# An encoder layer on eight cores: dealing out the filling work by a running target, regrouping the attention steps, and loading weights in another way

**Profiler page.** How to read it: one execution, slowest core, us unless ns; L and a number is a source line. 1 busy time by engine, 2 the same in 40 slices (tenths; PEclk the granted TensorE clock), 3 DMA queues, 4 the chain that set the end, 5 groups by cost and what they waited for, 6 DMA issues and landing times.

```text
span 2330.2 us, 44712 instructions; the slowest of 8 cores (2318.2 to 2330.2 us)
## 1 busy us (share of the span) xinstructions
PE 2120.2 (91%) x16405; PEld 1126.0 (48%) x16405; DVE 1040.4 (45%) x2018; ACT 1181.7 (51%) x2212; POOL 195.6 (8%) x277
## 2 busy tenths in 40 slices
PE   0999999999889899999894879999999999999998
PEld 0455555555555555555552434444444444444444
DVE  0455555554455655545643444333333333333332
ACT  0566666566877788888883732232323232322222
POOL 1122222222111101000000000000000000000000
PEclk9999999999999999999996989999999999999999
DMA  9322222221455434432155641302020212121201
GB/s 165 102 98 91 85 92 81 89 92 51 79 100 101 98 77 85 98 92 65 56 121 121 151 116 55 100 10 100 11 99 24 86 36 74 37 73 37 68 19 55
DMA packets 101921, 185.68 MB, mean 80 GB/s; under 512 B 42625, under 2 KB 63442, under 8 KB 99282
## 3 DMA queue, kind: packets, MB, share of 16 engines
q1 hardware_dynamic: 62882, 140.84, 18.1%
q0 software_dynamic: 38832, 41.98, 12.5%
HBM read 164.28 MB, written 60.49 MB: 96 GB/s over the span
## 4 chain that ended last, share of the span: by engine, by line
PE 84%; DMA 7%; DVE 4%; issue 2%; ACT 2%; another core or an unknown queue 0%; SPq 0%; DVEq 0%; POOL 0%; ACTq 0%; POOLq 0%
PE ps L943 20%; PE ps L930 19%; PE ps L707 15%; PE ps L910 10%; PE ps L961 6%; PE ps L826 5%; DMA s_gs_in<-gsub 2%; DMA x1s<-s_xre 1%; DMA s_qT<-qs 1%; DMA s_xre<-xp 1%; PE ps L859 1%; PE ps L698 1%; PE ps L725 1%; DMA s_oc<-gsc 1%; PE ps L690 1%
## 5 line engine op out<-in xcount | busy, mean ns | idle before, releaser
L982 ACT ACTIVATE s_PT<-ps,s_k_btab 128x1024 bf16<-128x1024 f32 (+1 forms) x544 | 572.0, 1086 | 178.5 <-PE ps L961 148.2
L930 PE MATMUL ps<-s_fT,s_Wup 128*128 128x512 bf16 (+1 forms) x2304 | 456.7, 360 | 17.3 <-DVE s_fT L1474 12.7
L943 PE MATMUL ps<-s_Wdn,s_upT 128*128 128x512 bf16 (+1 forms) x2112 | 460.9, 379 | 0.0
L707 PE MATMUL ps<-s_Win,s_hT 128*128 128x512 bf16 (+1 forms) x1584 | 376.0, 381 | 0.0
L910 PE MATMUL ps<-s_KV,s_PT 128*128 128x130 bf16 x4224 | 347.8, 227 | 30.9 <-DVE s_accS L1421 30.9
L930 PEld LDWEIGHTS ps<-s_fT,s_Wup 128*128 128x128 bf16 x2304 | 209.0, 98 | 260.7 <-issue 22.6
L910 PEld LDWEIGHTS ps<-s_KV,s_PT 128*128 128x128 bf16 x4224 | 257.4, 100 | 139.6 <-issue 133.4
L943 PEld LDWEIGHTS ps<-s_Wdn,s_upT 128*128 128x128 bf16 (+1 forms) x2112 | 206.4, 98 | 243.1
L1134 ACT ACTIVATE s_rst<-ps 128x512 f32<-128x512 f32 (+1 forms) x288 | 158.4, 555 | 310.5 <-PE ps L930 305.0
L1486 DVE TENSOR_TENSOR s_upT<-s_rst 128x512 bf16<-128x512 f32 (+1 forms) x288 | 183.0, 640 | 267.1 <-ACT s_rst L1134 266.9
L961 PE MATMUL ps<-s_qT,s_KV 64*128 64x256 bf16 (+1 forms) x2176 | 216.6, 278 | 39.0 <-DMA s_qT<-qs 28.3
(11 more groups left out here) (183 smaller groups left out, 1932.5 us busy)
## 6 DMA issues: line engine op xcount, KB each, us to landing
s_xin<-xp SPq DMA_DIRECT2D x32, 512.0 KB, 4.4
s_x1r<-x1s SPq DMA_DIRECT2D x32, 512.0 KB, 4.7
s_xres<-x1s SPq DMA_DIRECT2D x32, 512.0 KB, 4.7
yp<-s_yf SPq DMA_DIRECT2D x32, 512.0 KB, 3.0
s_xre<-xp SPq DMA_DIRECT2D x19, 512.0 KB, 3.8
x1s<-s_xre SPq DMA_DIRECT2D x19, 512.0 KB, 4.6
kp<-s_kf SPq DMA_DIRECT2D x32, 256.0 KB, 3.1
vp<-s_vf SPq DMA_DIRECT2D x32, 256.0 KB, 2.1
```

What stands on the lines that cost most here:

```text
L707: ins = pe.matmul(bank[b][0:nt, 0:c1 - c0], lhsT=hT[o % 2][:, kc, 0:nt], rhs=win(kc, c0, c1), start=kc == 0, stop=kc == 7, skip_group_chec ...
L930: ins = pe.matmul(bank[b][:, 0:ntk], lhsT=Wup[:, kc, c_ * 128:(c_ + 1) * 128], rhs=fT[gp % 2][:, kc, 0:ntk], start=kc == 0, stop=kc == 7, ...
L943: ins = pe.matmul(bank[b][0:nt, :], lhsT=upT[:, c_, kk * 128:kk * 128 + nt], rhs=Wdn[c_ // 8][:, c_ % 8, n * 512:(n + 1) * 512], start=c_ ...
L982: act.activation(out=PT[n % NPT][:, :, 0:w], in_=ps[:, 2 + 2 * sl:4 + 2 * sl, 0:w], func=AF.Exp, bias=C["btab"][:, bi:bi + 1])._wait_ge(S[ ...
```

**Old kernel.**

| | before |
|---|---|
| time, median of 3 runs | 2355.06 us (2335.13 to 2673.07) |
| profiled execution: its time / span of its slowest core | 2332.05 us / 2330.2 us |
| spans of the 8 cores | 2318.2 to 2330.2 us |
| busy: TensorE, ScalarE, VectorE, GpSimd | 2120.2, 1181.7, 1040.4, 195.6 us |
| chain that ended last | TensorE 84%, DMA 7%, VectorE 4%, ScalarE 2% |
| casting DMA queue | 41.98 MB written, 12.5% of the 16 engines' time |

**Task.**

```python
def layer_forward(x, S0, past_k, past_v, start, lam_init, ...):
    h = rms(x, g_pre_mix)
    z = h @ w_in                                   # 1024 -> 3088 columns
    q_g, k_g, v_g, r_g, a_g, q_d, k_d, v_d = jnp.split(z, SPLITS, axis=-1)
    gate = jax.nn.log_sigmoid(a_g @ w_gate_up + b_gate) / GLA_TAU
    S_new, o_g = gla_scan(S0, qg, kg, vg, gg)      # gated linear attention, chunks of 64
    o_g = rms(o_g, g_gla_out) * jax.nn.silu(rg)
    # differential attention, 4 heads, chunk-causal, ALiBi
    p = softmax(s1 + bias) - lam * softmax(s2 + bias)
    o_d = rms(p @ v, g_subln) * (1.0 - lam_init)
    x = x + rms(concat([o_g, o_d]) @ w_out, g_post_mix)
    f = rms(x, g_pre_ffn)
    f = jnp.square(jax.nn.relu(f @ w_ff_up)) @ w_ff_down   # 1024 -> 4096 -> 1024
    return x + rms(f, g_post_ffn), kd, vd, S_new
```

**Change tried.**

1. The groups of queries come in the order 0, 8, 7, 9, 6, ..., 14, 1, 15 in place of 7, 8, 6, 9, ..., 0, 15.
2. The filling work was spread evenly within each half of a pair of groups. Now one running target (0.32 us of filling for each step) holds through the whole stage, with the jobs of a group (its two tiles of output projection and its share of the sample's units) open 9 steps after the group's last step. Work on the normalization for the MLP is placed at fixed steps of the last group.
3. The MLP weights were loaded by casting DMAs of 1 MB and 2 MB (counted as written), many at a time. Now they go in pieces of half that size (1 MB read), each at a step of its own in the attention stage; the last 6 pieces of w_ff_down go out during the first MLP group.
4. w_in is loaded in float32 by the queue of SyncE into a staging place, and cast by VectorE, ScalarE and GpSimd in shares of 7, 5 and 4 sixteenths. The small constants of the first tile are issued ahead of it.
5. The queries are projected transposed (weights as the stationary operand, 32 matmuls of 128 columns for each tile in place of 8 of 512), so their 4 transposes per tile are gone; the factor 0.125 moves from the queries to the keys, and the copy out of PSUM stays on ScalarE.

```diff
-GSEQ = [g for k in range(NG // 2) for g in (NG // 2 - 1 - k, NG // 2 + k)]
+GSEQ = [0] + [g for k in range(1, NG // 2) for g in (NG // 2 - 1 + k, NG // 2 - k)] + [NG - 1]
...
-UNITS = [3, 3, 3, 3, 2, 2, 0, 0]
+FILL = 0.32
+UNITS = [1, 1, 2, 1, 2, 1, 2, 2, 2, 2, 1]
...
+    for i, kind in enumerate(("T", "V", "R", "K2", "Q2", "V2")):
+        k = [e[0:2] for e in tl].index((kind, 0))
+        tl.insert(k, ("WL", i, 0, True, 0.0))
...
+    for gi in range(NG - 1):
+        p, q = TILES[2 * gi:2 * gi + 2]
+        w = tile_fill(p, q)
+        if sample:
+            n = UNITS[gi]
+            w = merge(w, [e for j in sample[:n] for e in j])
+            del sample[:n]
+        back.append((last_of[gi] + 9, place_rows(expand(w), p, q)))
+    back.append((end0 + 20, expand(back_events(0) + [("WC", 0)])))
...
+    for i, t in enumerate(ts):
+        at_step(end0 + 6 + 11 * i, ("FX", t))
+        at_step(end0 + 10 + 11 * i, ("FN", t))
+        at_step(end0 + 15 + 11 * i, ("FT", t))
+    for i, kc in enumerate((4, 5, 7)):
+        at_step(120 + 60 * i, ("WU", 2 * kc))
+        at_step(130 + 60 * i, ("WU", 2 * kc + 1))
+    for i in range(10):
+        at_step(end0 + 17 + 5 * i, ("WD", i))
...
+            target = FILL * (n - 8) + (GAP_FILL if gap else 0.0)
+            while done < target - 1e-6 and n >= hold:
+                if not cur:
+                    if back and back[0][0] <= n:
+                        cur = back.pop(0)[1]
+                    else:
+                        done = max(done, target - 0.6)
+                        break
+                ev = cur.pop(0)
+                done += ev[4]
+                tl.append(ev)
+                if ev[0] == "W0":
+                    hold = n + 2
+                if ev[0] == "SR":
+                    at_step(n + 10, ("GL", 0), ("SF", 0))
+                    at_step(n + 13, ("SG", 0))
+                    for j in range(8):
+                        at_step(n + 6 + 7 * j, ("WU", j))
+                    at_step(n + 62, ("WU", 12))
+                    at_step(n + 69, ("WU", 13))
...
+            elif kind == "Q2":
+                for h in range(4):
+                    for kc in range(8):
+                        ins = pe.matmul(bank[b][:, h * 128:h * 128 + nt], lhsT=win(kc, c0 + h * 128, c0 + (h + 1) * 128),
+                                        rhs=hT[o % 2][:, kc, 0:nt], start=kc == 0, stop=kc == 7, skip_group_check=True)
...
-                    pe.transpose(bkb[b][:, h, 0:nt], qd[0:nt, h * 128:(h + 1) * 128], ident[0:nt, 0:nt])
                     ins = pe.transpose(bkb[b][:, 4 + h, 0:nt], kb[0:nt, h * 128:(h + 1) * 128], ident[0:nt, 0:nt])
...
+    def cast_part(i, e):
+        n = 8 * (WGRP[i][1] - WGRP[i][0])
+        a, z = {"dve": (0, 7), "act": (7, 12), "pool": (12, 16)}[e]
...
-                    dve.tensor_scalar(qTst[o % 2][:, :, :], bkb[b][:, 0:4, :], 0.125, None, ALU.mult)
-                    dve.tensor_copy(KV[:, :, (o - 1) * 128:o * 128], bkb[b][:, 4:8, :]).then_inc(gfree[b], 1)
+                    dve.tensor_scalar(KV[:, :, (o - 1) * 128:o * 128], bkb[b][:, 4:8, :], 0.125, None,
+                                      ALU.mult).then_inc(gfree[b], 1)
...
-        for i, (g0, g1) in enumerate(WGRP):
-            pool.dma_start(out=Win[:, 8 * g0:8 * g1].rearrange("p (a n) -> p a n", a=2),
-                           in_=win_d[:, 8 * g0:8 * g1].rearrange("p (a n) -> p a n", a=2)).then_inc(S["win%d" % i], 16)
...
-                for kc in (range(6) if o == 0 else range(6, 8)):
-                    pool.dma_start(out=Wup[:, kc, :].rearrange("p (a n) -> p a n", a=2),
...
+                pool.dma_start(out=Wup[:, kc, half * 2048:(half + 1) * 2048],
+                               in_=wup_d[:, kc * 4096 + half * 2048:kc * 4096 + (half + 1) * 2048]).then_inc(S["wup%d" % kc], 16)
+            elif kind == "WD":
+                q, piece = o // 4, o % 4
+                pool.wait_ge(S["pv"], last_step(4 * (NG - 1) + q) + 1)
+                pool.dma_start(out=Wdn[q][:, 2 * piece:2 * piece + 2, :], in_=wdn_d[
...
+        def load_w(i):
+            g0, g1 = WGRP[i]
+            sp.dma_start(out=wst[i][:, :], in_=win_d[:, 8 * g0:8 * g1]).then_inc(S["wl%d" % i], 16)
         load_x(0)
...
+        for nm in [nm for grp in CONST_GROUPS[0:3] for nm in grp]:
+            load_const(nm)
+        load_w(0)
         load_x(1)
+        for nm in CONST_GROUPS[3] + CONST_GROUPS[4]:
+            load_const(nm)
+        for i in range(1, 5):
+            load_w(i)
...
+        sp.wait_ge(S["win0"], 3)
+        load_w(5)
```

More of the change, by code:

```diff
@@ L177, in back_events, with sample_jobs @@
     return [("W0", o), ("W1", o), ("W2", o), ("WB", o)]
[L180 to L183, removed]
+def sample_jobs():
+    jobs = []
+    for m in range(16):
+        ev = [("SK1", m), ("SK2", m)]
         if m > 0:
             ev.append(("SP", m - 1))
-        ev.append(("SS", m))
-        ev.append(("SX", m))
-    return ev
+        jobs.append(ev + [("SS", m), ("SX", m)])
+    jobs.append([("SP", 15), ("SSN", 0), ("SXN", 0)] + [("SPN", b) for b in range(4)] + [("SE", 0), ("SR", 0)])
+    return jobs
 def cost(ev):
@@ L293, in timeline, with at_step @@
     late = []
[L294 to L305, removed]
+    last_of = {}
+    for n, s_ in enumerate(steps):
+        last_of[s_[0]] = n
+    end0 = last_of[NG - 2] + 1
+    back = []
+    sample = sample_jobs()
+    for gi in range(NG - 1):
[6 more added lines that the diff above has]
+        back.append((last_of[gi] + 9, place_rows(expand(w), p, q)))
+    assert not sample
+    back.append((end0 + 20, expand(back_events(0) + [("WC", 0)])))
+    timed = {}
+    def at_step(n, *evs):
+        timed.setdefault(n, []).extend(expand(list(evs)))
+    for i, e in enumerate(("KV", "U", "F", "O")):
+        at_step(i, (e, NT))
+    at_step(4, ("OR", NT))
+    at_step(5, ("OB", NT), ("BG", 0))
+    ts = ffn_tiles(0)
+    at_step(end0, ("LF", 0))
+    for i, t in enumerate(ts):
[7 more added lines that the diff above has]
+        at_step(end0 + 17 + 5 * i, ("WD", i))
+    done = 0.0
+    hold = 0
+    cur = []
+    if True:
+        for i, n in enumerate(range(len(steps))):
             gi, h, m, g = steps[n]
@@ L335, in timeline @@
             late = [d for d in late if d[1] > 0]
[L336 to L342, removed]
+            tl.extend(timed.get(n, []))
+            target = FILL * (n - 8) + (GAP_FILL if gap else 0.0)
[18 more added lines that the diff above has]
+                    at_step(n + 69, ("WU", 13))
+            done += sum(e[4] for e in timed.get(n, []) if e[0] == "FT")
             if gap:
                 value()
+    assert max(timed) < len(steps)
+    tl += cur
+    for _, w in back:
+        tl += w
     tl += [(d[0][0], d[0][1], 0, True, 0.0) for d in sorted(late, key=lambda d: d[1])]
@@ L357, in timeline @@
                 ev += fin.get(c, [])
+                if c % 2 == 1 and c < 13:
+                    ev.append(("WD", 10 + c // 2))
         for k in range(max(len(tiles), len(nxt))):
@@ L401 @@
     ["c%d" % i for i in range(len(CONST_GROUPS))]
-    + ["win%d" % k for k in range(6)] + ["wout", "gu", "lamin", "sgl"]
+    + ["win%d" % k for k in range(6)] + ["wl%d" % k for k in range(6)] + ["wout", "gu", "lamin", "sgl"]
     + ["xin0", "xin1", "ss", "ln", "rs", "xn", "L", "Eg", "Eg1", "Sg", "G2", "kb", "qkh", "qkh_d", "SU", "Sb0", "osq",
@@ L580, in build_program @@
     HB = 2 * (T + NT * VW)
+    wst = [None] * 6
+    cur[0] = kv0
+    for i in range(4):
+        wst[i] = at("wst%d" % i, [128, 8 * (WGRP[i][1] - WGRP[i][0])], F32)
+    wst[4] = at("wst4", [128, 4096], F32, where=w0)
+    wst[5] = at("wst5", [128, 4096], F32, where=kv0)
     cur[0] = base
@@ L699, in pe_prog @@
                                     start=kc == 0, stop=kc == 7, skip_group_check=True)
+                full(ins, b)
+            elif kind == "Q2":
+                nt = ntok(o)
+                c0 = PROJ[kind][0]
+                if o == 0:
+                    pe.wait_ge(S["win%d" % WSEM[kind]], 3)
+                for h in range(4):
+                    for kc in range(8):
+                        ins = pe.matmul(bank[b][:, h * 128:h * 128 + nt], lhsT=win(kc, c0 + h * 128, c0 + (h + 1) * 128),
+                                        rhs=hT[o % 2][:, kc, 0:nt], start=kc == 0, stop=kc == 7, skip_group_check=True)
                 full(ins, b)
@@ L844, in pe_prog @@
                     freed(pe, ("KV", 0))
+                    freed(pe, ("Q2", 0))
                 for kt in range(4):
@@ L994, in act_prog @@
             st = stat[o % 4]
-            if kind == "XA":
+            if kind == "WL":
+                out, in_ = cast_part(o, "act")
+                act.copy(out=out, in_=in_)._wait_ge(S["wl%d" % o], 16).then_inc(S["win%d" % o], 1)
+            elif kind == "XA":
                 if o >= 2:
@@ L1031, in act_prog @@
                 act.copy(out=vg[o % 2][0:nt, :], in_=bank[b][0:nt, :])._wait_ge(gfull[b], c + 1).then_inc(gfree[b], 1)
```

(57 more changed lines are left out.)

61 lines of the change are left out of this document (27 added, 34 removed).

**Effect.** The kernel now needs 3.8% less time.

The changed kernel took 2251.08 us (median of 5 runs, 2244.68 to 2510.78) against 2335.13 us for the kernel before (median of 5, 2332.83 to 2673.07); the ratio is 0.9617, with a 95% interval of 0.9575 to 0.9658. The long runs on both sides are a state of the chip in which the cores of one die show a lower clock; ratios are taken without them. The profiled execution took 2247.16 us, its slowest core spans 2245.6 us.

A forecast was written before the change was run, and what follows sets the result against it. TensorE was taken to set the time in every stage. From 2332 us, less 28 (start), 40 (idle time), 8 (clock) and 5 (fill), plus 13 (query projection), came 2264 us, between 2225 and 2312.

The forecast's parts named there:

- the start: Kernel start: with constants and first weight group ahead, tile 0 is through near 53 us, not 81: 28 us less.
- the even fill: Attention stage: the even fill and the regrouped steps were to be worth 5 us more.
- a loss: Transposed query projection: 32 matmuls of 128 columns take 2.6 us a tile, so 33 tiles lose 13 us.
- the attention and its turn to the MLP: Attention's end and fill: 40 us of idle time, 8 us from the clock and 5 us from the fill gained.
- Loads of 1 MB, spaced, should take that wait away: Turn to the MLP: spaced weight loads remove the 27.1 us query-load wait and some smaller ones, 40 us of idle time.
- The idle time at the turn: From 1200 to 1400 us TensorE is idle for 62 us; 40 us of it was to go.
- The clock behind the wait: Turn from attention to MLP: granted clock of 0.82 to 0.85, from which 8 us were to be gained.
- The stated way to lose: Query projection: a tile's 32 weight loads not hidden, 5.2 us a tile, 97 us in all; 2348 us. Slower: 0.05.

**Why the prediction was right, and where it was not.**

The time was forecast as 2264 us and came out at 2251 us, faster as forecast, by 84 us in place of 68. The terms were less good than the sum: the start was taken too large, the even fill far too small, a loss was forecast that did not come, and these errors partly cancelled. Start and query projection together were forecast at 15 us and gave 18.5 us; the attention and its turn to the MLP at 53 us, and gave 66.9 us. So the nearness of the sum is in part luck.

**The main cause** is in the attention stage, which fell from 801.6 to 734.7 us, 66.9 of the 84.6 us. It is the new way of dealing out the filling work, by a running target, in the new order of groups. With the new order alone on the old kernel the stage took 790.2 us; with order and new dealing, and the MLP weights still loaded in one burst, it took 735.0 us; the new list of weight loads on top gave 734.7 us. Added in this sequence, 11 us belong to the order, 55 us to the dealing, 0.3 us to the list of loads. In another sequence the shares would differ: the list of loads alone took 21 us off the old kernel's stage, mostly the same wait for the queries. The running target without the new order was not measured, and what came with it (when jobs open, where the MLP's normalization stands) was not parted from it.

The 55 us are two things. About 20 us are the wait for the last group's queries: the new dealing finishes the sample's attention 23 steps earlier, so the burst of weight loads starts at step 413 and no longer at 436, and is nearly through when the queries are loaded at step 471. The other 35 us lie in the groups early in the stage, above all where the old dealing with the new order gave 0.7 us of filling a step and the new one 0.3. That they come from filling that is even is supported by two runs, but not parted into its shares: raising the target from 0.32 to 0.45 us a step, so that the filling came in lumps, brought the ratio to the kernel before from 0.9617 to 0.9734, 27 us lost; leaving out the two free steps behind a tile's transposes brought it to 0.9686, 16 us lost, mainly as waits for VectorE's copy of the transposed tile, 28.0 against 16.4 us.

**"Loads of 1 MB, spaced, should take that wait away": the wait went, but not by this.** The wait of 27.1 us was read rightly as a query load caught behind a burst. The step that failed is that the spacing of the loads is what takes it away. The loads were not spaced: the changed kernel issued eight pieces, which its list puts 7 steps apart, within 4.3 us, because nothing made GpSimd wait for the steps. And with the whole burst of 8.4 MB put back, the changed kernel took 2245.3 us and had no wait for queries. On the old kernel the new list alone did take the wait away (2307.9 us, 26.5 us faster), where six of its pieces had gone out 290 us or more ahead, two went out later, and the burst was half as big.

What counts is the time from the burst to the moment at which TensorE wants the queries. In the kernel before and with the new order alone TensorE had them 62 us after the first load of the burst was issued; it was ready for them 35 us after it in the one, and waited for 27.1 us, and 43 us after it in the other, and waited for 19.5 us. In the changed kernel with the burst put back the queries were loaded only 61 us after the burst began, landed within 6.2 us, and nothing waited.

The idle time at the turn, over the last 166 us of the attention, fell from 53.3 to 22.4 us, 31 us where 40 were forecast. The clock behind the wait went with it: in the stretch from 1240 to 1260 us of the kernel before TensorE was busy for 1.9 of 20 us, and the granted clock was 0.50, the lower of its two levels; the last 166 us of the attention now show 0.94 against 0.84. What this is worth in time, forecast as 8 us, no run shows by itself.

```profile
1240.00:1260.00 20.00, 1.92 (x14) 0.86 (x14) 1.75 (x5) 2.51 (x4) 0.00 (x0) 0.50 0.87 191
```

The Trainium skill, "TensorE: Matmul & The Clock Gate", § Part 1: The HAM clock gate, says that the engine drops to half its clock when idle and comes back when busy; the trace agrees, with 0.50 in that stretch and 1.00 from 1280 to 1300 us, when TensorE was busy for 18.6 of 20 us.

**"The even fill and the regrouped steps are worth 5 us": this term was the worst.** Beside the 27.0 us of the group in which the queries were waited for, the attention gained 40 us. The prediction looked at the turn to the MLP, with the longest wait of the stage, and took most of the other idle time as fixed. But the stage had 115 us idle, of which one wait explains 27; the other 88 us were some sixty waits, none over 7.5 us, 69 us of them for VectorE, above all for the copies of the accumulators (30.9 us, 20 waits) and of the transposed tiles (23.9 us, 14 waits). In the changed kernel these are 16.9 and 16.4 us. The attention's idle time apart from the wait for queries fell from 87 to 59 us: a third of the kernel's gain of 84.6 us lay in short waits. Another 11 us are busy time of TensorE, which no run explains; the granted clock of the stage rose from 0.94 to 0.96.

**"Tile 0 will be through near 53 us instead of near 81 us, 28 us less."** It was 61.7 us instead of 77.7 us (the 81 us was read too late), 16 us less, and 18.5 us at the first exponential. The rate of 334 GB/s was near (316 GB/s between 10 and 57 us), but the loads had to wait for the constants, and the last weight group was there only at 56 us, cast at 58 us, so that tile 0 ran at the pace of the loads. That TensorE did not begin before 62 us in the kernel before was not for want of weights: it waited for constants queued behind them. With the constants ahead and the casting loads kept, it began at 13.3 us, and tile 0 was through at 63.4 us. The plain float32 loads with casts on three engines are worth under 2 us there; at the first exponential the difference is 6.4 us, of which the rest stays open. From 2 to 52 us of the kernel before the casting queue wrote 7.49 MB of bfloat16, so it read 14.98 MB of float32; with 1.07 MB of plain loads that makes 321 GB/s read, no less than the 316 GB/s with float32 loads.

The Trainium skill, "DMA: Bandwidth & Descriptors", § Where 436 GB/s comes from, gives about 358 GB/s as the HBM limit of one core (a stack's 716 GB/s over its two cores), which binds transfers from HBM to SBUF; both rates here lie under it, which fits loads that are bound by what is read, though no run here tests it.

**"33 tiles lose 13 us" by the transposed query projection: nothing was lost.** A matmul of 128 columns was priced at 0.082 us, taken from the attention's value product; it measured 0.061 us in runs of 32. That makes 1.96 us for 32, and 8 of 512 columns take 1.95 us. The value product goes in short runs between other work: at 900 to 906 us of the kernel before, at a granted clock of 1.00, 6 matmuls take 0.51 us and 8 take 0.63 us, so by these two each further one costs some 0.06 us and a run some 0.15 us by itself. Its mean is a price for short runs, not for a run of 32. With four transposes a tile saved, the front stage behind tile 0 fell from 487.1 to 484.6 us. The stated way to lose, weight loads that are not hidden, did not occur (its price, at 5.2 in place of 2.2 us for 33 tiles, is 99 us, not 97).

The MLP was forecast unchanged by silence, and was: 963.8 and 964.6 us. Near its start TensorE waits once for gate outputs, 8.6 us before and 11.4 us after; this is still to be had.

**What to carry to other kernels.**

Where one engine is fed by a main chain and by filling work, look at the sum of the short waits beside the longest one: deal the filling out evenly by a target over all steps, and leave steps free between a transpose and the product that needs its copy. A load that a later step needs must stand well behind a burst of big loads: here it cost nothing when it came 61 us after the start of a burst of 8.4 MB, and 27.1 us when it came 32 us after. A place in a list of events spaces loads only if the engine that issues them waits for something at that place; see in the trace when they really went out. At a kernel's start send the small constants first; whether the weights were cast by the DMA or by the engines made under 2 us for the first tile here.

**What the runs showed of the hardware.**

The cast on GpSimd took nearly twice as long when VectorE cast at the same time. The timeline of the changed kernel, GpSimd and then VectorE:

```profile
28.17 1.90 POOL L1606 CAST s_Win<-s_wst 128x1024 bf16<-128x1024 f32 x1 [7.97 <-DMA s_wst<-win]
...
42.78 1.03 POOL L1606 CAST s_Win<-s_wst 128x1024 bf16<-128x1024 f32 x1
```

```profile
28.07 1.09 DVE L1247 CAST s_Win<-s_wst 128x1792 bf16<-128x1792 f32 x1 [8.46 <-DMA s_wst<-win]
...
40.58 1.07 DVE L1247 CAST s_Win<-s_wst 128x1792 bf16<-128x1792 f32 x1
```

At 28 us both begin together, and GpSimd takes 1.90 us; at 42.78 us VectorE's cast has been over for 1.1 us, and the same cast takes 1.03 us, though VectorE is at work on smaller pieces (64 partitions of 256) then. All six casts go by this: 1.89 to 1.93 us in the four that begin with VectorE's, 1.03 us in the other two. VectorE's own time is the same in both. GpSimd comes last of the three engines in each group, so the tile waits for it. The Trainium skill, "GPSIMD Engine Reference", § 1. Specifications, says that GpSimd shares its SBUF interfaces with VectorE, and that they contend when VectorE's instruction is in a 2-port mode or has two inputs in SBUF; these rows fit that, though no run here shows in which mode VectorE's cast was.
